# Recurrent mixer: later levels of the triangular inverse on four quadrants, output products reordered by quadrant

**Profiler page.** How to read it: one execution, slowest core, us unless ns; L and a number is a source line. 1 busy time by engine, 2 the same in 40 slices (tenths; PEclk the granted TensorE clock), 3 DMA queues, 4 the chain that set the end, 5 groups by cost and what they waited for, 6 DMA issues and landing times. The chain is left out here.

```text
span 1688.1 us, 33755 instructions
## 1 busy us (share of the span) xinstructions
PE 1509.6 (89%) x13439; PEld 1234.6 (73%) x13439; DVE 1168.0 (69%) x1567; ACT 746.3 (44%) x1148; POOL 266.1 (16%) x278
## 2 busy tenths in 40 slices
PE   4789999799999997989999998978898999999981
PEld 1456666699999996576776777857777888888871
DVE  1159883689877736576777777564588788889874
ACT  3112223542323234352452442243477777778863
POOL 3321110332222220110101101001101111011111
PEclk8799998899999989999999997886999999999996
DMA  8795651188766502201101010041998999999984
GB/s 325 218 325 187 201 190 50 66 262 248 245 205 215 167 31 77 82 7 43 33 23 43 8 43 4 4 171 56 360 361 315 348 365 367 392 390 368 364 307 156
DMA packets 157424, 321.55 MB, mean 190 GB/s; under 512 B 13155, under 2 KB 104629, under 8 KB 151157
## 3 DMA queue, kind: packets, MB, share of 16 engines
q1 hardware_dynamic: 129590, 200.79, 33.1%
q0 software_dynamic: 26416, 114.28, 19.6%
q10 hardware_dynamic: 1296, 4.72, 0.7%
HBM read 298.63 MB, written 24.25 MB: 191 GB/s over the span
## 5 line engine op out<-in xcount | busy, mean ns | idle before, releaser
L3177 DVE TENSOR_TENSOR gate_up_low<-expert_gate_up,gate_up_high 128x1408 fp32r<-128x1408 f32 x107 | 168.7, 1621 | 27.2 <-ACT gate_up_high L3101 26.9
L3001 PE MATMUL banks<-gate_up_high,gathered_split 128*128 128x512 f32 (+1 forms) x432 | 167.7, 388 | 11.7 <-DVE gate_up_low L3177 6.7
L3003 PE MATMUL banks<-gate_up_high,gathered_split 128*128 128x512 f32 (+1 forms) x432 | 164.2, 380 | 0.0
L3002 PE MATMUL banks<-gate_up_low,gathered_split 128*128 128x512 f32 (+1 forms) x432 | 163.5, 379 | 0.0
L3101 ACT ACTIVATE gate_up_high<-expert_gate_up 128x1408 fp32r<-128x1408 f32 x107 | 144.0, 1375 | 33.7 <-PE banks L3003 25.8
L3173 DVE TENSOR_TENSOR down_low<-front,down_high 128x1024 fp32r<-128x1024 f32 x99 | 118.8, 1220 | 52.4 <-ACT down_high L3094 52.1
L3094 ACT ACTIVATE down_high<-front 128x1024 fp32r<-128x1024 f32 x99 | 102.7, 1053 | 76.8 <-PE banks L3003 61.4
L1358 DVE SCALAR_TENSOR_TENSOR mod_sums<-next_mod_w,silu_cond,mod_sums 128x2048 f32<-128x2048 f32 x48 | 125.5, 2661 | 2.0 <-DMA mod_sums<-in_mod_b 2.0
L1207 PE MATMUL banks<-ffn_in_high,gate_up_w_high 128*128 128x384 f32 x352 | 119.2, 338 | 4.6 <-DVE ffn_in_low L1339 4.6
L1209 PE MATMUL banks<-ffn_in_high,gate_up_w_low 128*128 128x384 f32 x352 | 118.8, 337 | 0.0
L1208 PE MATMUL banks<-ffn_in_low,gate_up_w_high 128*128 128x384 f32 x352 | 118.7, 337 | 0.0
(11 more groups left out here) (455 smaller groups left out, 3489.3 us busy)
## 6 DMA issues: line engine op xcount, KB each, us to landing
front<-in_moe_w_down POOLq DMA_DIRECT2D x99, 512.0 KB, 5.7
expert_gate_up<-in_moe_w_up SPq DMA_DIRECT2D x57, 704.0 KB, 8.5
expert_gate_up<-in_moe_w_gate SPq DMA_DIRECT2D x57, 704.0 KB, 8.9
next_mod_w<-in_mod_w POOLq DMA_DIRECT2D x24, 1024.0 KB, 5.2
late_w<-in_mod_w POOLq DMA_DIRECT2D x16, 1024.0 KB, 5.2
mixed_by_channel<-in_moe_w_up SPq DMA_DIRECT2D x19, 704.0 KB, 9.4
mixed_by_channel<-in_moe_w_gate SPq DMA_DIRECT2D x19, 704.0 KB, 8.4
front<-in_ffn_w_gate SPq DMA_DIRECT2D x22, 512.0 KB, 6.1
```

Source lines behind the costliest of these rows:

```text
L3001: nc.tensor.matmul(out, a[0], b[0], start=first, stop=False)
L3002: nc.tensor.matmul(out, a[0], b[1], start=False, stop=False)
L3003: return nc.tensor.matmul(out, a[1], b[0], start=False, stop=last)
L3177: v.tensor_tensor(WL[:, u % SPLIT, :], raw[u % RAW], WH[:, u % SPLIT, :], ALU.subtract).then_inc(low, 1)
```

**Timings so far.**

| | us |
|---|---|
| median of 3 runs (lowest, highest) | 1685.9 (1684.88, 1693.08) |
| span of the profiled execution | 1688.1 |
| TensorE busy (PE) | 1509.6 (89%) |
| VectorE busy (DVE) | 1168.0 (69%) |
| ScalarE busy (ACT) | 746.3 (44%) |

**Task.**

```python
def wkv_scan(r, w, k, v, kk, a, s0, reverse):
    ...
    def step(s, inp):
        r_t, w_t, k_t, v_t, kk_t, a_t = inp
        sa = jnp.einsum("bhvk,bhk->bhv", s, kk_t)
        s = (s * w_t[:, :, None, :] - sa[..., None] * (kk_t * a_t)[:, :, None, :]
             + v_t[..., None] * k_t[:, :, None, :])
        return s, jnp.einsum("bhvk,bhk->bhv", s, r_t)

    s_fin, o = lax.scan(step, s0, xs, reverse=reverse)
    return jnp.swapaxes(o, 0, 1), s_fin
...
    for dr, (wl, al) in enumerate(((wl_f, al_f), (wl_b, al_b))):
        ...
        o_d, s_d = wkv_scan(rh, hd(w), k_mod, vh, kk, a, s0[:, dr].astype(f32), dr == 1)
    o = outs[0] + outs[1]
```

**Change tried.** From level 1 on, a batch's results no longer land on the half that their operands came from. The batches x and tr send each block from its chunk's half of the rows to its head's half of the columns (`to_heads`), and w sends it back (`to_chunks`), so the four blocks of a direction use the four quadrants. The results lie in two PSUM banks for each tile, which VectorE and ScalarE read with another access pattern (`crossing`). At the last level the inverse lies by heads, so the old term is brought back with the product: `kept` is multiplied by the identity into the same sums, and VectorE copies instead of adding. The state and output products keep their operands and quadrants; their loops are ordered so that successive matmuls go to different quadrants.

```diff
--- before.py
+++ after.py
@@ -1821,6 +1821,7 @@
         u_bank, state_bank = (lambda n: 0 if n < 2 else 4), (lambda n: 2 + n)
         score_banks = ((0, 1), (2, 3), (5, 7))
         first_bank = lambda j: R.PS[:, 1 if j else 7, 256:256 + P]
+        crossing = lambda t: R.PS[:, 2 * t:2 * t + 2, 0:2 * C].rearrange("p s (d n) -> p d s n", d=2)
         tm_bank = {"0a": 3, "0b": 5, "1a": 7, "1b": 3, "2a": 5, "2b": 7}
 
         with nc.Block() as block:
@@ -1945,12 +1946,43 @@
                             mm = nc.tensor.matmul(bank[HALVES[cp], q * C:(q + 1) * C], left[HALVES[cp], q, :], right[HALVES[cp], q, :], start=True, stop=True)
                     return mm
 
+                def crossed(t, d):
+
+                    return lambda side, half: B[2 * t + side][half, d * C:(d + 1) * C]
+
+                def to_heads(left, right, t):
+
+                    for d in range(2):
+                        out = crossed(t, d)
+                        for h in range(2):
+                            for cp in range(2):
+                                mm = nc.tensor.matmul(out(cp, HALVES[h]), left(cp, 2 * d + h), right(cp, 2 * d + h), start=True, stop=True)
+                    return mm
+
+                def to_chunks(left, right, t, kept=None):
+
+                    for d in range(2):
+                        out = crossed(t, d)
+                        if kept is not None:
+                            for cp in range(2):
+                                for h in range(2):
+                                    nc.tensor.matmul(out(h, HALVES[cp]), R.ident[HALVES[h], HALVES[h]], kept[HALVES[h], 2 * d + cp, :], start=True, stop=False)
+                        for cp in range(2):
+                            for h in range(2):
+                                mm = nc.tensor.matmul(out(h, HALVES[cp]), left[HALVES[h], 2 * d + cp, :], right[HALVES[h], 2 * d + cp, :],
+                                                      start=kept is None, stop=True)
+                    return mm
+
                 def levels(j):
                     more = j < LAST
                     for l in range(NL):
                         for t in tiles:
                             pe.wait_ge(act_done, act_at(f"tr{l - 1}_{t}.{j}" if l else f"t0_{t}.{j}"))
-                            blocks_times(B[t], AT[:, t], T[:, t]).then_inc(pe_done, pe_inc(f"x{l}_{t}.{j}"))
+                            if l == 0:
+                                mm = blocks_times(B[t], AT[:, t], T[:, t])
+                            else:
+                                mm = to_heads(lambda cp, q: AT[HALVES[cp], t, q, :], lambda cp, q: T[HALVES[cp], t, q, :], t)
+                            mm.then_inc(pe_done, pe_inc(f"x{l}_{t}.{j}"))
                         if more and l == 0:
                             pe.wait_ge(up_in, 48 * j + 96)
                             pe.wait_ge(dve_done, dve_at(f"bonus.{j}"))
@@ -1966,8 +1998,13 @@
                             pe.wait_ge(dve_done, dve_at(f"xm{l}_{t}.{j}"))
                             if l == 0:
                                 pe.wait_ge(act_done, act_at(f"tm{(1, 0, 2)[t]}{'bba'[t]}.{j}"))
-                            left, right = (TI, XM) if l < NL - 1 else (XM, TI)
-                            blocks_times(B[3 + t], left[:, t], right[:, t]).then_inc(pe_done, pe_inc(f"w{l}_{t}.{j}"))
+                            if l == 0:
+                                mm = blocks_times(B[3 + t], TI[:, t], XM[:, t])
+                            elif l < NL - 1:
+                                mm = to_chunks(TI[:, t], XM[:, t], t)
+                            else:
+                                mm = to_chunks(XM[:, t], TI[:, t], t, kept=TI[:, t])
+                            mm.then_inc(pe_done, pe_inc(f"w{l}_{t}.{j}"))
                         if more and l == 0:
                             pe.wait_ge(act_done, act_at(f"th0.{j + 1}"))
                             lora("rate0", j + 1)
@@ -1976,7 +2013,8 @@
                         if l < NL - 1:
                             for t in tiles:
                                 pe.wait_ge(dve_done, dve_at(f"up{l}_{t}.{j}"))
-                                blocks_turned(B[t], T[:, t]).then_inc(pe_done, pe_inc(f"tr{l}_{t}.{j}"))
+                                to_heads(lambda cp, q: T[HALVES[cp], t, q, :], lambda cp, q: R.ident[HALVES[cp], HALVES[cp]], t)\
+                                    .then_inc(pe_done, pe_inc(f"tr{l}_{t}.{j}"))
 
                 def products(j):
                     for t in tiles:
@@ -2021,10 +2059,11 @@
                             t, cp = divmod(chunks[s], 2)
                             c = HALVES[cp]
                             pe.wait_ge(dve_done, dve_at(f"u{s}_{3 if n > 1 else n}.{j}"))
-                            for h in range(2):
-                                out = B[state_bank(n)][HALVES[h], HD:2 * HD]
-                                nc.tensor.matmul(out, TM[c, t, 2 + d, HALVES[h]], TM[c, t, 6, HALVES[h]], start=True, stop=False)
-                                mm = nc.tensor.matmul(out, TM[c, t, 4 + d, HALVES[h]], U[c, t, d, h, :], start=False, stop=True)
+                            for x in range(2):
+                                for h in range(2):
+                                    out = B[state_bank(n)][HALVES[h], HD:2 * HD]
+                                    right = U[c, t, d, h, :] if x else TM[c, t, 6, HALVES[h]]
+                                    mm = nc.tensor.matmul(out, TM[c, t, 2 + 2 * x + d, HALVES[h]], right, start=(x == 0), stop=(x == 1))
                             mm.then_inc(pe_done, pe_inc(f"s{s}_{n}.{j}"))
                         if ahead is not None:
                             project(s // 2, ahead, range(4 * (s % 2) + 2, 4 * (s % 2) + 4))
@@ -2034,12 +2073,13 @@
                     for n in range(4):
                         pe.wait_ge(dve_done, dve_at(f"s{len(CHAINS[n][2]) - 1}_{n}.{j}"))
                     for t in tiles:
-                        for h in range(2):
-                            for cp in range(2):
-                                c, out = HALVES[cp], B[vu_banks[cp]][HALVES[h], t * C:(t + 1) * C]
-                                for d in range(2):
-                                    nc.tensor.matmul(out, TM[c, t, 6, HALVES[h]], Q2[c, t, 2 * d + h, :], start=(d == 0), stop=False)
-                                    mm = nc.tensor.matmul(out, U[c, t, d, h, :], Q1[c, t, 2 * d + h, :], start=False, stop=(d == 1))
+                        for d in range(2):
+                            for x in range(2):
+                                for h in range(2):
+                                    for cp in range(2):
+                                        c, out = HALVES[cp], B[vu_banks[cp]][HALVES[h], t * C:(t + 1) * C]
+                                        left, right = ((TM[c, t, 6, HALVES[h]], Q2), (U[c, t, d, h, :], Q1))[x]
+                                        mm = nc.tensor.matmul(out, left, right[c, t, 2 * d + h, :], start=(d + x == 0), stop=(d + x == 2))
                     mm.then_inc(pe_done, pe_inc(f"vu.{j}"))
                     if j + 2 < PAIRS:
                         pe.wait_ge(raw_ready, raw_at("r", j + 2))
@@ -2196,7 +2236,8 @@
                     for l in range(NL - 1):
                         for t in tiles:
                             act.wait_ge(pe_done, pe_at(f"tr{l}_{t}.{j}"))
-                            nc.scalar.activation(TI[:, t, :, :], four(B[t][:, 0:256]), ACT.Copy).then_inc(act_done, act_inc(f"tr{l}_{t}.{j}"))
+                            nc.scalar.activation(TI[:, t, :, :].rearrange("p (d s) n -> p d s n", d=2), crossing(t), ACT.Copy)\
+                                .then_inc(act_done, act_inc(f"tr{l}_{t}.{j}"))
                         if more and l == 0:
                             rate(j + 1)
                         if l == 1 and j:
@@ -2442,13 +2483,18 @@
                     for l in range(NL):
                         for t in tiles:
                             dve.wait_ge(pe_done, pe_at(f"x{l}_{t}.{j}"))
-                            v.tensor_tensor(by_d(XM[:, t, :, :]), by_d(four(B[t][:, 0:256])), level_mask(1 + l), ALU.mult).then_inc(dve_done, dve_inc(f"xm{l}_{t}.{j}"))
+                            product = crossing(t) if l else by_d(four(B[t][:, 0:256]))
+                            v.tensor_tensor(by_d(XM[:, t, :, :]), product, level_mask(1 + l), ALU.mult).then_inc(dve_done, dve_inc(f"xm{l}_{t}.{j}"))
                         if more:
                             in_level(l, "xm", j + 1)
                         for t in tiles:
                             dve.wait_ge(pe_done, pe_at(f"w{l}_{t}.{j}"))
-                            dst = T if l < NL - 1 else TI
-                            v.tensor_tensor(dst[:, t, :, :], dst[:, t, :, :], four(B[3 + t][:, 0:256]), ALU.add).then_inc(dve_done, dve_inc(f"up{l}_{t}.{j}"))
+                            if l == NL - 1:
+                                i = v.tensor_copy(by_d(TI[:, t, :, :]), crossing(t))
```

(4 more changed lines are left out.)

**Predicted.** TensorE was taken as the limit in the last turn's levels, with VectorE becoming it in full turns. 5 × 3.2 + 5 + 5 × 1.8 + 3 + 2 = 35 us, less a fifth, 28 us: 1658 us, range 1640 to 1680.

**Effect.** Faster: a run takes 1.4% less time than it did.

| | median us | lowest to highest | ratio to before (95% interval) |
|---|---|---|---|
| before | 1687.03 | 1684.88 to 1693.08 | |
| with the change | 1666.01 | 1661.73 to 1667.45 | 0.9862 (0.9836 to 0.9888) |

The change makes the kernel faster by 21.0 us; 1658 us was predicted. The six turns, taken in the two traces from VectorE's first bonus product to its last read of a variance, fall by 24.5 us, from 372.70 to 348.19 us. The rest of the span runs the same code before and behind the turns.

What follows compares the result with a forecast made beforehand.

Steps and rivals of the forecast that it cites:

- The output products come down from 3.50 to about 1.5 us, and that lies on the path: Output products, 96 matmuls in 3.50 us, take two times 0.75 us: about 1.8 us a turn, 3 us in the last.
- the 0.3 us for the state products: State products in each turn: their reordered matmuls give 0.3 us a turn, 2 us in the sum.
- The levels gain 3.2 us in each of five turns and 5 us in the last: Recurrent mixer's levels: 3.2 us in each of five turns, at most 6.0 us; 5 us in the last turn.
- A batch of 48 matmuls takes 0.75 us on four quadrants where it took 1.40 us on two: Twelve of the levels' fourteen batches lose 0.65 us each; last turn's levels fall from 4.20 to about 2.9 us.
- VectorE becomes the limit in turns 1 to 5: Levels of the five full turns: TensorE sheds about 7 us, VectorE then limits, so 3.2 us a turn is counted.
- The discount of a fifth, for waits that form anew: Whole sum of gains: a fifth taken off for newly formed waits, from 35 us to 28 us.
- The way to the other side, that the granted clock falls in the levels: Levels: thinner TensorE work lowers the clock, a batch takes 1.5 us again, about 1695 us; chance of slower 0.08.

**Why the prediction was right in its direction, and 8 us too low.**

The main cause of the gain is the new order of the products: alone it takes 14.4 us off the 372.7 us of the six turns, and the whole change takes off 24.5 us. The main cause of the missing gain is that TensorE's instructions did not come fast enough for four quadrants: the levels were to give 21 us and gave 9.0 us.

- *The output products come down from 3.50 to about 1.5 us, and that lies on the path.* Right. The output products take 1.45 us. The stretch that holds the chains and them falls from 20.74 to 18.45 us in turns 1 to 5 and from 15.85 to 12.41 us in the last; 1.8 + 0.3 us and 3 + 0.3 us had been counted, the 0.3 us for the state products. With the new order of the products alone the kernel takes 0.9911 of its time before.
- *The levels gain 3.2 us in each of five turns and 5 us in the last, 21 us in all.* This is the term that was mis-sized: counted with the products behind them, they gain 0.9 to 2.3 us, and 0.24 us in the last turn, 9.0 us in all. (The batches of the last turn alone gain 1.0 us, from 19.60 to 18.57 us.) The whole change thus saves 24.5 us in the turns and 21.0 us (ratio 0.9862) on the medians, where 28 us had been forecast.
- *A batch of 48 matmuls takes 0.75 us on four quadrants where it took 1.40 us on two, and a level falls from 4.20 to about 2.9 us.* The array can do this, and the 2.9 us left room for VectorE and ScalarE; the step that failed was to put the supply of instructions at nothing. TensorE's instructions come in blocks of 128 matmuls with their weight loads, one in 3.47 or 3.75 us where nothing else held the engine. At 1.40 us a batch, 128 matmuls last 3.73 us, and the supply does not show: there were no waits for issue in the turns before. So the kernel before already used its instructions about as fast as they came. In the last turn's levels with the change, TensorE was busy 2.6 to 2.8 us with each 128 matmuls and stood still for the rest. A lone dense batch, from which the 0.75 us was read, can live on what had come in ahead; how much that is was not measured.
- *That the supply is the cause* is shown from two sides. With the kernel before and each of the last turn's matmuls from level 1 on issued twice, the copy on an idle quadrant, the stretch of that turn's fourteen batches grew from 19.6 to 33.1 us, with stops after every 128 matmuls, though the array had room for all. With the change and half the matmuls from level 1 on, for the same columns on the same quadrants (the backward direction's inverse is then incomplete, and only the turns are read), the levels, with the products behind them, took 25.2 us in turns 1 to 5 and 19.4 us in the last, 24.2 us less than before over six turns. So the 21 us could be had once the instructions were fewer. The whole change's levels are 15.2 us slower than these. Its stops there that the traces show, those put down to issue and three in the last turn put down to VectorE, last 11.1 us; the other 4 us are not assigned, as that kernel also loads half as many weights.
- *VectorE becomes the limit in turns 1 to 5.* Not so: it is busy 17.58 of 21.85 us in a middle turn's levels, and with half the matmuls the same VectorE work went through 2.2 us faster, so it was not what held them.
- *The discount of a fifth, for waits that form anew.* It took 7 us off a sum of 35 us. New waits did form, the stops above, but the share was a round one, worked out from nothing. The sum stood 10.5 us above the 24.5 us measured in the turns, the discounted 28 us only 3.5 us above: that the number came as near as it did is in part luck.
- *The way to the other side, that the granted clock falls in the levels.* It did not: it is 1.00 there in all six turns, though TensorE shows only 15.65 of 18.57 us busy in the last one. The chains of the last turn run at a lower granted clock in both kernels (0.66 before, 0.72 after, over twelve microseconds).

Outside the turns the code is the same, and its time differs by several microseconds from trace to trace, as the difference between 24.5 us in the turns and 21.0 us in the medians does; whether there is more to it was not looked into. What sets the 3.47 or 3.75 us of a block stays open.

**What to carry to other kernels.**

Before small matmuls are packed on more quadrants, count them: in these traces a long stream that would pass 128 matmuls in less than about 3.5 us was held by its instructions, not by the array. Packing it more tightly gained 0.24 us in the last turn's levels with the products behind them; halving the number of matmuls, each with twice the columns, gained 4.7 us. A rate read from one short batch need not hold for a long stream. In a timeline, stops at equal numbers of instructions, whatever batch they fall in, are the sign, even where the list of waits names another engine that had long been done.

**What the runs showed of the hardware.**

- Instruction supply of TensorE: stops every 128 matmuls, 3.47 or 3.75 us apart, with the instruction queue's packets of about 16 KB between them. Where the last turn's matmuls were issued twice, eight such stops took 11.6 us.
- One fp32 matmul call of these kernels is two matmuls in the trace, each with a weight load: 24 calls are a batch of 48.
- Matmuls of 64 rows by 128 columns of the array, sent by turns to the two halves of the rows, took 1.38 us for 24, 57.5 ns each. Those of 64 by 64 on four quadrants took 0.75 us for 48, 15.6 ns each.
- Interleaving alone, with operands, sums and quadrants kept, brought 96 matmuls from 3.50 to 1.45 us, 36 ns each where four calls in a row (eight matmuls) went to one quadrant and 15 ns where each call went to another.
